# Last RMSNorm: another split of the sum and of the root; heads: a head's two tiles of squares added by DVE

### What does this kernel compute?

```python
def rmsnorm(x, g):
    y = x * lax.rsqrt(jnp.mean(x * x, axis=-1, keepdims=True) + EPS)
    return y * g
...
# mLSTM mixer, per head (H_A = 4, DV = 256)
    h = num / jnp.maximum(jnp.abs(den), jnp.exp(-m_t))[..., None]
    ...
    h = h * lax.rsqrt(jnp.mean(h * h, axis=-1, keepdims=True) + EPS)
    h = h.reshape(B, S, V_W) * g_out * jax.nn.sigmoid(o)
    return h @ w_out
...
# two layers: x = x + mixer(rmsnorm(x)); x = x + swiglu(rmsnorm(x)); at the end:
    y = rmsnorm(x, g_final)
```

### What was edited?

Heads 0 to 2: DVE adds the second tile of squares to the first, and PE sums the one tile that results, with two passes; head 3 stays as it was. Last norm: DVE sums the squares of seven tiles, and PE adds the eighth as a second matmul into the same bank; the root and reciprocal become ScalarE's Ln and then Exp with scale -0.5. All four residual stages: the small ScalarE instruction that brings a table in is now ahead of the eight squares (Sqrt for three of them, Ln for the last), no longer behind them.

```diff
             def square_sums(h):
-                pe.wait_ge(num_sq, h + 1)
                 if h > 0:
                     pe.wait_ge(f_ok, h)
-                for j in range(2):
-                    ins = pe.matmul(bank[NSQ][:, 0:TOK], ones[:, :], nsq[:, j, h, :], start=(j == 0), stop=(j == 1))
+                if h < H - 1:
+                    pe.wait_ge(sq_sum, h + 1)
+                    ins = pe.matmul(bank[NSQ][:, 0:TOK], ones[:, :], nsq[:, 0, h, :], start=True, stop=True)
+                else:
+                    pe.wait_ge(num_sq, h + 1)
+                    for j in range(2):
+                        ins = pe.matmul(bank[NSQ][:, 0:TOK], ones[:, :], nsq[:, j, h, :], start=(j == 0), stop=(j == 1))
                 ins.then_inc(nsq_mm, 1)
...
             ffn(1, M_GU1, M_DOWN1)
-            sum_squares(4)
+            pe.wait_ge(acc_ok, 4)
+            pe.matmul(bank[SSQ][:, 0:TOK], ones[:, :], acc[:, :], start=True, stop=False)
+            pe.wait_ge(squared, 4 * KD)
+            pe.matmul(bank[SSQ][:, 0:TOK], ones[:, :], sq[:, KD - 1, :], start=False, stop=True).then_inc(ssq_mm, 1)
...
             def new_residual(stage):
+                act.activation(scratch[:, :], ones[:, 0:1], ACT.Ln if stage == 3 else ACT.Sqrt)
                 for o in range(KD):
                     act.wait_ge(added, KD * stage + o + 1)
                     act.activation(sq[:, o, :], xT[:, o, :], ACT.Square).then_inc(squared, 1)
-                act.activation(scratch[:, :], eps_t[:, :], ACT.Sqrt)
...
-            root(4)
+            act.wait_ge(ssq_mm, 5)
+            link(act.activation(rms[:, :], bank[SSQ][:, 0:TOK], ACT.Ln, bias=eps_t[:, :], scale=1.0 / D))
+            act.activation(rinv[:, :], rms[:, :], ACT.Exp, scale=-0.5).then_inc(rms_ok, 1)
...
+            def add_squares(h):
+                dve.wait_ge(num_sq, h + 1)
+                dve.tensor_tensor(nsq[:, 0, h, :], nsq[:, 0, h, :], nsq[:, 1, h, :], ALU.add).then_inc(sq_sum, 1)
...
                 if i % 2 == 0:
                     if h >= 1:
+                        add_squares(h - 1)
                         mean_square(h - 1)
                 elif h >= 1:
                     gate_head(h - 1)
+            add_squares(H - 2)
             mean_square(H - 2)
...
                 for o in range(KD):
+                    if stage == 3 and o == KD - 1:
+                        total(KD - 2)
...
-            inverse(4)
+            dve.wait_ge(full_ok, 5 * KD)
+            dve.wait_ge(rms_ok, 5)
```

More of the change, by code:

```diff
@@ L335, in build @@
         v_ok, c_mm, c_dve, vt_tr, vt_ok = (sem(x) for x in ("v_ok", "c_mm", "c_dve", "vt_tr", "vt_ok"))
-        num_mm, num_sq, nsq_mm, f_ok, f_root, h_ok, sig_ok, v_ones = (
-            sem(x) for x in ("num_mm", "num_sq", "nsq_mm", "f_ok", "f_root", "h_ok", "sig_ok", "v_ones"))
+        num_mm, num_sq, sq_sum, nsq_mm, f_ok, f_root, h_ok, sig_ok, v_ones = (
+            sem(x) for x in ("num_mm", "num_sq", "sq_sum", "nsq_mm", "f_ok", "f_root", "h_ok", "sig_ok", "v_ones"))
         cn_mm, cn_ok = sem("cn_mm"), sem("cn_ok")
@@ L1448, in total @@
                     elif o < KD - 1:
-                        link(dve.tensor_tensor(acc[:, :], acc[:, :], sq[:, o, :], ALU.add))
-                    else:
+                        ins = dve.tensor_tensor(acc[:, :], acc[:, :], sq[:, o, :], ALU.add)
+                        if stage == 3 and o == KD - 2:
+                            ins.then_inc(acc_ok, 1)
+                        else:
+                            link(ins)
+                    elif stage < 3:
                         dve.tensor_tensor(acc[:, :], acc[:, :], sq[:, o, :], ALU.add).then_inc(acc_ok, 1)
                 for o in range(KD):
+                    if stage == 3 and o == KD - 1:
+                        total(KD - 2)
                     dve.wait_ge(used, m0 + units_to(o, nk))
@@ L1457, in add_residual @@
                     dve.tensor_scalar(full[:, o, :], xT[:, o, :], gain[:, at + o:at + o + 1], None, ALU.mult).then_inc(full_ok, 1)
-                    if o >= 2:
+                    if o >= 2 and not (stage == 3 and o == KD - 1):
                         total(o - 1)
@@ L1461, in add_residual @@
                         between(o)
-                total(KD - 1)
+                if stage < 3:
+                    total(KD - 1)
             add_residual(0, M_AOUT, KD, G_FFN, lambda o: new_state(o + 5) if o < 3 else None)
```

### Where does the old version spend its time?

How to read it: one execution, slowest core, us unless ns; L and a number is a source line. 1 busy time by engine, 2 the same in 40 slices (tenths; PEclk the granted TensorE clock), 3 DMA queues, 4 the chain that set the end, 5 groups by cost and what they waited for, 6 DMA issues and landing times.

```text
span 562.4 us, 10105 instructions; the slowest of 8 cores (559.9 to 562.4 us)
## 1 busy us (share of the span) xinstructions
PE 552.1 (98%) x4329; PEld 539.4 (96%) x4329; DVE 187.4 (33%) x497; ACT 132.1 (23%) x281; POOL 3.6 (1%) x8
## 2 busy tenths in 40 slices
PE   8999999999999999999999999999999999999994
PEld 7999998889999999999999999999999999999994
DVE  3653138655536421212111232444224212111113
ACT  5665426263521200000000132311002000000001
POOL 0000000000000100000000000000000000000000
PEclk8999999999999999999999999999999999999998
DMA  8979579412332799989888788785688888888821
GB/s 224 302 213 318 183 210 288 145 37 75 115 112 75 261 272 299 314 289 263 295 269 277 263 254 258 222 261 185 195 300 265 285 266 273 263 266 274 272 86 42
DMA packets 37092, 127.48 MB, mean 227 GB/s; under 512 B 4372, under 2 KB 6552, under 8 KB 37016
## 3 DMA queue, kind: packets, MB, share of 16 engines
q1 hardware_dynamic: 36464, 125.62, 70.9%
q10 hardware_dynamic: 584, 1.22, 0.9%
HBM read 125.04 MB, written 1.78 MB: 226 GB/s over the span
## 4 chain that ended last, share of the span: by engine, by line
PE 96%; DVE 1%; DMA 1%; ACT 1%; SPq 0%; issue 0%; DVEq 0%; ACTq 0%
PE bank L483 47%; PE bank L516 24%; PE bank L693 7%; PE bank L553 6%; PE bank L493 2%; PE bank L720 2%; PE bank L593 1%; DMA raw<-w_keys 1%; PE bank L582 1%; PE bank L878 1%; PE bank L770 1%; PE bank L594 0%; PE bank L760 0%; PE bank L748 0%; PE bank L560 0%; PE bank L879 0%
## 5 line engine op out<-in xcount | busy, mean ns | idle before, releaser
L483 PE MATMUL bank<-full,raw 128*128 128x144 f32 x2144 | 268.3, 287 | 0.8 <-DVE cols_s L1324 0.8
L483 PEld LDWEIGHTS bank<-full,raw 128*128 128x128 f32 x2144 | 264.3, 190 | 1.4 <-DVE cols_s L1324 1.1
L516 PE MATMUL bank<-hid,raw 128*128 128x144 f32 x704 | 86.6, 286 | 0.0
L516 PEld LDWEIGHTS bank<-hid,raw 128*128 128x128 f32 x704 | 86.4, 190 | 0.0
L1478 DVE TENSOR_TENSOR summed<-bank,rinv 128x144 f32<-128x144 f32 x44 | 13.5, 307 | 131.2 <-PE bank L483 131.1
L1109 ACT ACTIVATE sg<-summed 128x144 f32<-128x144 f32 x44 | 14.2, 323 | 148.8 <-DVE summed L1479 148.8
L1455 DVE TENSOR_TENSOR xT<-xT,bank 128x144 f32<-128x144 f32 x32 | 9.7, 304 | 104.7 <-PE bank L516 104.7
L1097 ACT ACTIVATE sq<-xT 128x144 f32<-128x144 f32 x32 | 10.3, 323 | 125.4 <-DVE xT L1455 125.4
L1164 DVE TENSOR_TENSOR lo<-raw,hi 128x1024 fp32r<-128x1024 f32 x21 | 25.3, 1219 | 26.1 <-ACT hi L918 26.1
L516 PE MATMUL bank<-gated,raw 128*128 128x144 f32 x256 | 31.6, 286 | 0.0
L516 PEld LDWEIGHTS bank<-gated,raw 128*128 128x128 f32 x256 | 31.4, 190 | 0.0
(11 more groups left out here) (248 smaller groups left out, 512.1 us busy)
## 6 DMA issues: line engine op xcount, KB each, us to landing
raw<-units SPq DMA_DIRECT2D x208, 512.0 KB, 4.8
xp<-prior_x SPq DMA_DIRECT2D x7, 512.0 KB, 6.7
raw<-prior_x SPq DMA_DIRECT2D x7, 512.0 KB, 4.8
raw<-prior_t SPq DMA_DIRECT2D x6, 512.0 KB, 8.8
raw<-w_keys SPq DMA_DIRECT2D x3, 520.0 KB, 8.5
rows<-rows_d ACTq DMA_DIRECT2D x1, 864.0 KB, 9.7
xT<-own SPq DMA_DIRECT2D x4, 144.0 KB, 7.6
raw<-w_keys SPq DMA_DIRECT2D x2, 260.0 KB, 5.5
```

The costliest lines, as they stand in the source:

```text
L483: ins = pe.matmul(out, raw_piece(m)[:, k, :], x[:, k, :], start=(k == 0), stop=(k == KD - 1))
L516: ins = pe.matmul(bank[b][:, 0:TOK], raw_piece(m)[:, t % KD, :], x[:, k, :], start=(k == 0), stop=(k == nk - 1))
```

### What were the times without the change?

| what | value |
|---|---|
| time, median of 3 | 563.62 us (563.55 to 564.24) |
| profiled execution | 564.23 us, span of its slowest core 562.4 us |
| PE busy | 552.1 us, 98% of the span |
| DVE / ScalarE busy | 187.4 us (33%) / 132.1 us (23%) |
| chain that ended last | PE 96%, DVE 1%, DMA 1%, ACT 1% |
| granted clock, mean of a core | 0.993 to 0.997 |
| a DVE add of two 128 x 144 tiles, the last of the kernel (L1451) | 0.31 us |
| PE's last sum of squares (L536), from 555.95 | 0.51 us |
| ScalarE's Ln at L1002, from 64.96; then copies alone until its Exp at L1015 | 0.32 us |

### Faster or slower?

Run time went up by 0.92%.

The kernel after takes 568.86 us (568.2 to 569.72), beside 563.55 us for the kernel before in the same comparison: ratio 1.0092, 95% interval 1.0077 to 1.0107, or +5.3 us. The profiled execution took 568.95 us, with a span of 567.1 us on its slowest core, core 2.

The account below looks back on a forecast made before the run. PE was taken to bound the kernel where the change acts, a serial chain over ScalarE, PE and DVE at the end; 3.55 - 0.24 + 0.36 - 0.2 = +3.5 us gave 567.1 us, range 566.2 to 569.5.

Parts of the forecast that it names:

- Direction and place: Whole kernel: slower by over 0.2% at chance 0.91, the largest term being +3.55 us in the heads stage.
- Head 0: Heads stage: PE waits for DVE's add behind two remainders, 3.8 us late, less 0.24 saved: +3.55 us.
- Heads 1 and 2: Heads stage: first, DVE free in time, -0.24 us; second, add behind DVE's gate product, +0.36 us after the saving.
- The end: Last square to first product: Exp loads a table after Ln, 1.28 us; early table and absent reciprocal pay: -0.2 us.
- The clock: PE's new idle stretch: the clock could fall there; no row prices it, so the range leans upward.

### Why was the prediction right, and which term it lacked?

**The main cause.** PE waited 3.5 us for head 0's sum because the DVE add came after two remainders (subtractions that wait for ScalarE's rounding of the next weights) in DVE's program order, and on six of eight cores the granted clock then fell to 1.2 GHz. With head 0's add put alone into the kernel before, it took 569.42 us; with the whole change, but the adds of heads 0 and 1 ahead of the remainders, 563.45 us, beside 563.75 for the kernel before.

**Direction and place: right.** The forecast was 567.1 us, slower, with head 0 as the large term. Measured were 568.86 us, 1.8 us above the forecast and within its range of 566.2 to 569.5 only because the range leaned upward. Reading DVE's order off the rows was enough: its idle time ahead of the remainders (4.59 us) is no free time for an instruction that stands behind them.

**Head 0, forecast +3.55 us: right as to the wait.** From the last load ahead of head 0's sum to the first behind it PE took 3.52 us more on core 0, which kept its clock (4.11 for 0.59), and 3.70 us more on the slowest core. Of the latter about 0.2 is already the lower clock: the two loads of the sum take 0.50 us there, and 0.30 on a core that kept its clock.

**Heads 1 and 2, forecast -0.24 and +0.36: right.** Head 1 was to save two passes without a wait, head 2 to wait for an add behind DVE's gate product. Measured -0.24 and +0.32. For head 2 DVE's gate product ends at 172.92, the add at 173.13, and PE loads at 173.24.

**The end, forecast -0.2: right in size.** The path from the last square to the first product is 0.18 us shorter. The forecast that Exp loads a table after Ln came from a load of 1.28 us at such a change earlier in the kernel before, and a load of 1.28 us came between the two here. The Trainium skill (ScalarE: Activation LUTs, Table sets: the hidden batching unit) counts one load for ln and then exp, as one set has both. The trace differs: no load stands between the sum and Ln, and one of 1.28 us between Ln and Exp, and the measurement decides; by that rule the end would, as an estimate, have gained 1.28 us more, about 1.5 us. With the new end put alone into the kernel before, it took 563.4 us, ratio 0.9988 (0.9978 to 0.9999).

**The clock: the step that failed.** The forecast named a fall of the clock as possible, gave no price, and left it to the upper side of the range; its sum had +3.5 us, and +5.3 came. In the profile after, six of eight cores ran at 0.50 of full speed after the wait; on the slowest 5.52 us passed for work that took 2.91 before, so +2.61 us in a single stretch. By the time from head 0's sum to head 1's, the lost clock cost three cores 2.7 to 2.8 us in all, three about 1.6, and two nothing; these two ended 3.2 and 3.8 us ahead of the slowest. With matmuls that nothing reads in PE's wait, which left it 0.35 us of idle time, all eight cores kept the full clock behind the wait, and the median span over cores and runs was 564.2 us, beside 566.1 after and 561.1 before. So the wait, net of the small terms, is worth about 3.1 us and the clock about 1.9 on the median core. The Trainium skill (TensorE: Matmul & The Clock Gate, Part 1: The HAM clock gate) says that the clock rests at half and that activity releases it. The traces agree, with 0.50 behind the idle stretch on six cores and 1.00 on all eight where PE was kept busy; on the other two cores the same idle stretch left the clock at 1.00.

**The time of the slowest core.** With PE kept busy in its wait the kernel took 567.85 us, only 1.0 us less than after. The slowest of eight cores is not always slow for the same reason: in the profile of before, and in that with PE kept busy, it was one whose clock was at 0.91 over its first 20 us. So the account of one core need not add up to the change in the kernel's time. Why single cores were late in the runs that were not profiled stays open.

### What carries over to other kernels?

Before a reduction step is moved from the bottleneck engine to an idle one, look at which instruction stands ahead of the new one in that engine's order and what it waits for: "idle" in the profile may be an engine held by the next instruction in its order. Here the change cost 5.3 us with the 0.3 us add behind two remainders that waited, and nothing that shows with the add ahead of them (563.45 us beside 563.75); even then the passes that PE saved were too few to show. Where a wait like this one of 3.5 us is put into a dense stream of matmuls, count the wait, and beside it a time at half the clock for the matmuls behind it: here 1.6 or 2.7 to 2.8 us, on six of eight cores.

### What had not been expected of the hardware

An idle stretch of 3.5 us in the middle of a stream of matmuls took the clock from six of eight cores in one kernel's profile and from all eight in another's, and not for equally long: core 3 was at 0.99 again from 156 to 158 us, while core 2 was at 0.50 until about 159. Cores with the same wait ended up to 3.8 us apart (563.3 to 567.1), where those of before lay within 2.5 (559.9 to 562.4).

The table load between Ln and Exp had been forecast at 1.28 us. What the trace adds is that nothing more comes with it: it begins 0.02 us after Ln's end (560.89 + 0.38, then 561.29), and Exp starts 0.01 us after its end (561.29 + 1.28, then 562.58), so the load alone is the price that shows.
